# Retention, dilated attention and a product-key expert layer on one core: wider weight chunks, a looser interleaving, gate products on ScalarE and value sums by fp32 matmuls

## The chip, the cores and the metric

One Trainium2 chip, one of its cores. The metric is the time of one launch on the device, in microseconds (us); lower is better. All arithmetic is fp32.

## The reference

One decoder layer for a prompt of 1024 tokens and 8 sample tokens, D_MODEL = 1024. Cut to what matters here:

```python
sh1, sc1, gt1, sh2, sc2, gt2 = adaln(c, w_ada, b_ada)
h = rmsnorm(x, g_norm1) * (1 + sc1) + sh1
rq, rk, rv, rg, aq, ak, av = mixer_projections(h, w_in, g_qn, g_kn)   # 7 x 512 columns
o_ret, o_att, state = core(rq, rk, rv, aq, ak, av)                    # retention and dilated attention
x = x + gt1 * mixer_output(o_ret, rg, o_att, g_ret, w_out)
h2 = rmsnorm(x, g_norm2) * (1 + sc2) + sh2
x = x + gt2 * peer(h2, w_pq, sub_keys, peer_u, peer_v)

def peer(xb, ...):                       # per block of 128 tokens, 8 heads, 16 experts each
    qh = (xb @ w_pq).reshape(128, 8, 2, 64)
    sc = einsum('thcq,hckq->thck', qh, sub_keys)
    s1, i1 = top_k(sc[:, :, 0], 16); s2, i2 = top_k(sc[:, :, 1], 16)
    top_s, top_pos = top_k(s1[..., :, None] + s2[..., None, :], 16)   # of the 256 pairs
    g = softmax(top_s)
    u = peer_u[eidx]; a = gelu(einsum('thkd,td->thk', u, xb))
    return einsum('thk,thkd->td', g * a, peer_v[eidx])
```

Each token reads 8 x 16 = 128 rows of `peer_u` and of `peer_v`, 1024 numbers each.

## The kernel before

Three stages follow each other: `condition` (the modulation table from `w_ada`), `decode` (the sample tokens) and `layer` (the prompt). The change is almost all in `layer`, which works on T = 8 tiles of 128 tokens.

**The expert loop.** The rows of `peer_u` and `peer_v` lie side by side in one table `uv`, so a gather (L855, on GpSimd's queue) brings for each of 128 tokens one row of 8 KB into a slot of `ring`, which has 8 slots. A head has 16 slots' worth of experts, taken in 8 groups of two; n counts tile and head (64), q the group, so there are 512 steps j = 8n + q. In a step VectorE makes two dot products with the token's `h2` (L1395, into `dot`), ScalarE takes the Gelu of both (L965), VectorE multiplies by the gate and by the inverse of its sum (L1411, into `act_h`), ScalarE scales the two value rows in place (L968), and TensorE sums them into `psA`, transposed, by eight 128 x 128 matmuls in transpose mode for each slot (L1134). Its last one increments `s_free`, and with that the next two gathers may start (L866). When a tile is done, VectorE scales the transposed sum by gt2 (L1404), TensorE turns it back (L1128), VectorE adds the residual (L1417), and SP stores it. Beside that VectorE chooses the experts of head n + 2, an eighth of the work in each step (`choose_next`); TensorE makes the scores of head n + AHEAD, AHEAD = 4 (L1115).

**The front.** The norms, projections, retention, attention, output projection and queries of tile t + 1 are interleaved with the steps of tile t. Each engine has a generator `front`, whose pieces are separated by `yield when(t, o)`: `Pace` lets a piece run after step `when(t, o)` of the engine's own loop. For t of 2 and more, `when` is (t - 1) x 64 - 32 + o, with o up to 68; for t = 1 it is o // 2; tile 0 runs before the loop. Nothing but this order and semaphores places the work: each engine runs its stream in order.

The weights (7 x 512 columns of `w_in`, 1024 of `w_out`, 1024 of `w_pq`) are loaded again for each tile on SP's queue, as 22 chunks of 1 MB: all 1024 rows and CW = 256 columns, so runs of 1 KB. There are NB = 3 buffers; chunk i waits for product i - 3 (L741). A product (L986) is 8 fp32 matmuls of 256 columns; the profile records each fp32 matmul as two. SP's order within a tile is written out at L798 to L820: chunks, stores of keys and values, the y of tile t - 2, the load of x_mid, w_out chunks, rows of gt1 and norm 2, x of the next tile, w_pq chunks.

In attention, heads go in pairs, seven steps for a pair: scores (L1053), `att_max` (L1222), Exp (L922), `turn_probs` (L992), `att_weigh` (L1232), `weighted` (L1068).

## Time and profile before

| | us |
|---|---|
| median of 3 runs | 3926.5 (3908.2 to 3930.0) |
| the profiled execution | 3911.7 |
| its span | 3909.9 |
| before the first dot product of the loop | 432 |
| the expert loop, 512 steps | 3446 |

| engine | busy us | share |
|---|---|---|
| TensorE, matmul | 2641.9 | 68% |
| VectorE | 2331.0 | 60% |
| ScalarE | 1770.7 | 45% |
| GpSimd | 1122.8 | 29% |
| 16 DMA engines | 1373 MB, mean 351 GB/s | 91% |

Of the 1373 MB, 1084 are on the queue of the gathers and 287 on SP's. The granted clock of TensorE is 0.795 of 2.4 GHz in the mean; it has two levels, 1.2 and 2.4 GHz. In such a table a busy share is a mean over stages with different limits; a DMA share is the mean over the 16 engines, and can come out a little over 1. A time in the lists of instructions is from the span's start. PE is TensorE, DVE VectorE, ACT ScalarE, POOL GpSimd, SP the engine that issues most loads.

### The profile page before, as it was taken

How to read it: one execution, taken by the hardware profiler on the slowest of the kernel's cores; microseconds unless marked ns; L12 is line 12 of the kernel's file. 1: busy time of each engine (PE TensorE's matmuls, PEld its weight loads, DVE VectorE, ACT ScalarE, POOL GpSimd, SP SyncE). 2: the span in 40 equal slices, each digit the busy share in tenths (PEclk: the TensorE clock that was granted, in tenths of full speed). 3: DMA queues.
4: the chain of work that ended last, by engine and by line, in shares of the span. 5: the costliest groups of instructions: out<-in, count | busy, mean ns of one | idle time of the engine just before them, and what ended most of it. 6: DMA issues, size and time to landing. Idle time of an engine off the chain costs nothing.

```text
span 3909.9 us, 37947 instructions
## 1 busy us (share of the span) xinstructions
PE 2641.9 (68%) x13651; PEld 2177.5 (56%) x13651; DVE 2331.0 (60%) x5816; ACT 1770.7 (45%) x2366; POOL 1122.8 (29%) x1054
## 2 busy tenths in 40 slices
PE   8777575676666766676666776676756767655555
PEld 2236464575556655565555665566655656554543
DVE  0222545457765686557765676557755577576775
ACT  0101344445544554445544554545544465454553
POOL 0000222223422233223332233322322233243443
PEclk9888786788778787787788778887778878777787
DMA  7846797899999999899999999898989999899998
GB/s 270 284 150 195 297 334 272 310 377 359 414 355 379 359 402 405 310 387 354 413 369 361 350 400 383 329 385 340 382 331 366 359 367 378 326 421 418 415 415 331
DMA packets 383772, 1373.34 MB, mean 351 GB/s; under 512 B 35168, under 2 KB 215888, under 8 KB 250208
## 3 DMA queue, kind: packets, MB, share of 16 engines
q0 software_dynamic: 149072, 1083.68, 69.6%
q1 hardware_dynamic: 234512, 287.23, 21.6%
q8 instruction: 107, 1.75, 0.2%
q14 instruction: 81, 0.66, 0.0%
HBM read 1356.74 MB, written 14.09 MB: 351 GB/s over the span
## 4 chain that ended last, share of the span: by engine, by line
PE 32%; DMA 20%; DVE 19%; ACT 18%; issue 3%; POOL 1%; DVEq 0%; POOLq 0%
PE pairA L1134 15%; PE pairS L986 12%; ACT pr_ring L968 10%; DMA pr_ring<-uv,pr_expert 10%; DVE pr_ring L1395 9%; DMA pr_w<-w_in 4%; DMA pr_w<-w_out 3%; DMA pr_w<-w_pq 3%; PE pairT L992 2%; ACT L965 2%; DVE pr_act_h L1411 1%; PE pairS L1053 1%; ACT pr_act_h L965 1%; POOL pr_ring L855 1%; ACT pr_sp L922 1%
## 5 line engine op out<-in xcount | busy, mean ns | idle before, releaser
L1134 PE MATMUL pairA<-sb_ident,pr_ring 128*128 128x128 f32 x8192 | 1389.6, 341 | 1009.7 <-ACT pr_ring L968 1006.4
L1134 PEld LDWEIGHTS pairA<-sb_ident,pr_ring 128*128 128x128 f32 x8192 | 1251.8, 180 | 1156.4 <-ACT pr_ring L968 1125.2
L855 POOL DMA_INDIRECT pr_ring<-uv,pr_expert x1024 | 1099.7, 1074 | 2492.2 <-PE pairA L1134 2175.9
L1395 DVE CUSTOM_DVE_ANT_0 pr_ring<-pr_ring,pr_h 128x1024 f32<-128x1024 f32 x1024 | 1222.6, 1222 | 135.3 <-DMA pr_ring<-uv,pr_expert 118.1
L968 ACT ACTIVATE pr_ring<-pr_ring,pr_act_h 128x1024 f32<-128x1024 f32 x1024 | 1120.1, 1141 | 157.3 <-DVE pr_act_h L1411 157.3
L986 PE MATMUL pairS<-pr_w,pr_hT 128*128 128x256 f32 x2304 | 572.3, 407 | 101.9 <-DMA pr_w<-w_in 51.8
L965 ACT ACTIVATE pr_act_h<-pr_dot 128x2 f32<-128x2 f32 x512 | 104.6, 204 | 1111.1 <-DVE pr_dot L1395 1109.2
L986 PEld LDWEIGHTS pairS<-pr_w,pr_hT 128*128 128x128 f32 x2304 | 468.9, 208 | 177.3 <-DMA pr_w<-w_pq 46.3
L1411 DVE SCALAR_TENSOR_TENSOR pr_act_h<-pr_act_h,pr_gsum,pr_gate_h 128x2 f32<-128x2 f32 x512 | 113.2, 221 | 603.8 <-ACT pr_act_h L965 603.5
L986 PE MATMUL pairS<-pr_w,pr_turned 128*128 128x256 f32 x512 | 135.4, 426 | 51.9 <-DMA pr_w<-w_out 47.4
L965 ACT ACT_TABLE_LOAD x127 | 162.9, 1283 | 2.2
L986 PEld LDWEIGHTS pairS<-pr_w,pr_turned 128*128 128x128 f32 x512 | 109.5, 219 | 71.3 <-DMA pr_w<-w_out 48.8
L1053 PE MATMUL pairS<-pr_kTva,pr_turned 64*128 64x512 f32 (+3 forms) x192 | 95.9, 614 | 6.8 <-DVE pr_st L1224 6.8
L146 PE MATMUL pairT<-ad_w,ad_cT 128*9 128x512 f32 x192 | 86.5, 605 | 9.9 <-DMA ad_w<-w_ada 9.9
L1320 DVE TENSOR_TENSOR pr_qk<-pairS,pr_rows 128x512 f32<-128x512 f32 x16 | 11.1, 692 | 133.1 <-PE pairS L986 133.1
L1222 DVE CUSTOM_DVE_ANT_0 pr_sp<-pairS,pr_dist 128x128 f32<-128x128 f32 (+7 forms) x64 | 48.4, 757 | 63.5 <-PE pairS L1053 58.9
L1395 DVE DVE_READ_ACCUMULATOR2_ANT pr_dot<- 128x1 f32 x1024 | 84.3, 82 | 0.0
L958 ACT ACT_TABLE_LOAD x64 | 82.1, 1283 | 1.1
L1192 DVE COPY pr_qk<-pairS 128x512 f32<-128x512 f32 x16 | 11.1, 692 | 106.6 <-PE pairS L986 106.6
L1068 PE MATMUL bank<-pr_kTva,pr_pt 128*128 128x65 f32 x504 | 68.8, 285 | 3.0 <-DVE pr_pt L1232 3.0
L1068 PEld LDWEIGHTS bank<-pr_kTva,pr_pt 128*128 128x128 f32 x504 | 66.6, 206 | 7.0 <-DVE pr_pt L1232 5.6
L1338 DVE MAX8 pr_top<-pr_work 128x8 f32<-128x128 f32 (+2 forms) x195 | 65.7, 337 | 4.6
(276 smaller groups left out, 1965.2 us busy)
## 6 DMA issues: line engine op xcount, KB each, us to landing
pr_w<-w_in SPq DMA_DIRECT2D x112, 1024.0 KB, 14.8
pr_w<-w_out SPq DMA_DIRECT2D x32, 1024.0 KB, 26.3
pr_w<-w_pq SPq DMA_DIRECT2D x32, 1024.0 KB, 18.8
ad_w<-w_ada SPq DMA_DIRECT2D x12, 2048.0 KB, 7.9
pr_ring<-uv,pr_expert POOLq DMA_INDIRECT x1024, 9.7
de_w<-w_in SPq DMA_DIRECT2D x7, 2048.0 KB, 11.0
pr_rows<-h SPq DMA_DIRECT2D x16, 512.0 KB, 32.5
de_kv<-k_sel SPq DMA_DIRECT2D x4, 1024.0 KB, 11.8
```

Of the source, the lines that this page charges most:

```text
L146: last = pe.matmul(ps[c % 2][0:NC9, :], cT[:, k, :], w[c % WBUF][:, k, :], start=(k == 0), stop=(k == KT - 1))
L855: pool.indirect_dma_start(ring[r][:], None, a["uv"], bass.IndirectOffsetOnAxis(ap=index, axis=0)).then_inc(s_g[r], 16)
L958: act.activation(gate_h[u][:], delta[u][:], ACT.Exp, accum_out=gsum[u][:, 0:1]).then_inc(s_ge, 1)
L965: act.activation(act_h[:, c], dot[:, c], ACT.Gelu).then_inc(s_gelu, 1)
L968: last = act.activation(ring[s % RING][:, D:2 * D], ring[s % RING][:, D:2 * D], ACT.Identity, scale=act_h[:, s:s + 1])
L986: last = pe.matmul(psS[:, at:at + CW], lhs[:, k, :], w[i % NB][:, k, :], start=(k == 0), stop=(k == KT - 1))
L992: last = pe.transpose(psT[:, at + k * P:at + (k + 1) * P], src[:, k * P:(k + 1) * P], ident[:])
L1053: last = pe.matmul(psS[:, c], aqT[e, h // 2, :], kT[e, h // 2, c], start=True, stop=True)
L1068: last = pe.matmul(out, pt[:, k * P:(k + 1) * P], va[:, k, h * VA:(h + 1) * VA], start=(k == 0), stop=(k == t))
L1134: last = pe.matmul(psA[:, k * P:(k + 1) * P], ring[s % RING][:, D + k * P:D + (k + 1) * P], ident[:], start=(h == 0 and s == 0 and k % 4 = ...
L1395: last = dve.tensor_tensor_reduce(ring[r][:, 0:D], ring[r][:, 0:D], h2[t % 2][:], 1.0, 0.0, ALU.mult, ALU.add, dot[:, s:s + 1])
L1411: dve.scalar_tensor_tensor(out=act_h[:, c], in0=act_h[:, c], scalar=gsum[u][:, 1:2], in1=gate_h[u][:, c], op0=ALU.mult, op1=ALU.mult)\
```

## The change

- `when`: tile t starts 16 instead of 32 steps ahead of its predecessor's loop position, o runs to 59 instead of 68; for t = 1 it is o x 3 // 4. All offsets are new. Heads of the attention come singly, every two steps.
- Weight chunks are 512 rows by 512 columns (runs of 2 KB, still 1 MB); two chunks, one after the other, accumulate one product of 512 columns.
- ScalarE multiplies the Gelu by a gate that VectorE has already divided by its sum (`gates`), one column at a time, and then makes a diagonal tile `dg` from the identity for each slot (four of them, so it waits for the group two back). It no longer touches the ring.
- TensorE sums the value rows with two fp32 matmuls of 512 columns for each slot, diagonal tile as the stationary operand. The sum is no longer transposed, so the turning back and its two semaphores go; gt2 comes as a row, loaded on SP's queue for each tile into `sp[1]`.
- AHEAD is 3. `hit` and `cand` share a buffer.

Cut to its core:

```diff
-    AHEAD = 4
+    AHEAD = 3
+    LEAD = 16
+    NDG = 4
+    CK = KT // 2
     def when(t, o):
-        return -1 if t == 0 else o // 2 if t == 1 else (t - 1) * STEPS - STEPS // 2 + o
+        return -1 if t == 0 else o * 3 // 4 if t == 1 else (t - 1) * STEPS - LEAD + o
@@ SP
+                ks, half = slice(c % 2 * CK, c % 2 * CK + CK), (c - NIN) // 2 % 2
                 if c < NIN:
-                    at = ORDER[c // 2] * HW + (c % 2) * CW
-                    src = w_in[:, :, at:at + CW]
+                    src = w_in[:, ks, ORDER[c // 2] * HW:(ORDER[c // 2] + 1) * HW]
...
+            def load_gt2(t):
+                spq.wait_ge(s_T, 15 * t)
+                if t >= 3:
+                    spq.wait_ge(s_out, t - 2)
+                spq.dma_start(gt2row, a["h2"][3:4, :].to_broadcast([P, D])).then_inc(s_gt2, 16)
@@ ScalarE, expert loop
+                act.wait_ge(s_gn, n + 1)
                 for q in range(GROUPS):
                     act.activation(act_h[:, c], dot[:, c], ACT.Gelu).then_inc(s_gelu, 1)
-                    act.wait_ge(s_coef, n * GROUPS + q + 1)
+                    act.wait_ge(s_gelu, j + 1)
                     for s in range(q * GRP, q * GRP + GRP):
-                        last = act.activation(ring[s % RING][:, D:2 * D], ring[s % RING][:, D:2 * D], ACT.Identity,
-                                              scale=act_h[:, s:s + 1])
+                        last = act.activation(act_h[:, s:s + 1], act_h[:, s:s + 1], ACT.Identity, scale=gate_h[u][:, s:s + 1])
+                    last.then_inc(s_coef, 1)
+                    act.wait_ge(s_coef, j + 1)
+                    if j >= NDG // GRP:
+                        act.wait_ge(s_free, j - NDG // GRP + 1)
+                    for s in range(q * GRP, q * GRP + GRP):
+                        last = act.activation(dg[s % NDG][:], ident[:], ACT.Identity, scale=act_h[:, s:s + 1])
                     last.then_inc(s_dg, 1)
@@ TensorE, product and expert loop
-                for k in range(KT):
-                    last = pe.matmul(psS[:, at:at + CW], lhs[:, k, :], w[i % NB][:, k, :],
+                for j in range(CK):
+                    k = c % 2 * CK + j
+                    last = pe.matmul(psS[:, at:at + 512], lhs[:, k, :], w[i % NB][:, j, :],
                                      start=(k == 0), stop=(k == KT - 1))
...
-                        for k in range(KT):
-                            last = pe.matmul(psA[:, k * P:(k + 1) * P],
-                                             ring[s % RING][:, D + k * P:D + (k + 1) * P], ident[:],
-                                             start=(h == 0 and s == 0 and k % 4 == 0), stop=False, is_transpose=True,
+                        for half in range(2):
+                            c = slice(half * 512, half * 512 + 512)
+                            last = pe.matmul(psA[:, c], dg[s % NDG][:], ring[s % RING][:, D + c.start:D + c.stop],
+                                             start=(h == 0 and s == 0), stop=(h == HP - 1 and s == TOPK - 1),
@@ TensorE, attention (offsets of the other engines move alike)
-                    for pair in range(4):
-                        p = 23 + 7 * pair
...
+                    scores(0)
+                    for h in range(1, H + 2):
+                        if h < H:
+                            yield when(t, 20 + 2 * h)
+                            scores(h)
+                        yield when(t, 21 + 2 * h)
+                        if h >= 2:
+                            weighted(h - 2)
+                        if h <= H:
+                            turn_probs(h - 1)
@@ VectorE, expert loop
+            def gates(n):
+                u = n % 2
+                dve.wait_ge(s_ge, n + 1)
+                step(dve.reciprocal(gsum[u][:, 1:2], gsum[u][:, 0:1]))
+                dve.tensor_scalar(gate_h[u][:], gate_h[u][:], gsum[u][:, 1:2], None, ALU.mult).then_inc(s_gn, 1)
...
-                    dve.wait_ge(s_gelu, n * GROUPS + q + 1)
-                    dve.scalar_tensor_tensor(out=act_h[:, c], in0=act_h[:, c], scalar=gsum[u][:, 1:2],
-                                             in1=gate_h[u][:, c], op0=ALU.mult, op1=ALU.mult)\
-                       .then_inc(s_coef, 1)
                     if q == 0 and h == 0 and t >= 1:
+                        dve.wait_ge(s_free, n * GROUPS)
+                        dve.wait_ge(s_gt2, 16 * t)
                         dve.wait_ge(s_xmid, 16 * t)
-                        dve.wait_ge(s_yb, t)
+                        step(dve.tensor_tensor(psA[:], psA[:], gt2row, ALU.mult))
                         dve.tensor_tensor(xmid[:], psA[:], xmid[:], ALU.add).then_inc(s_out, 1)
```

The new offsets of the front, against the old: first norm on VectorE 1 (5); first turn on TensorE 1 (5) and its copy on ScalarE 3 (5); chunk c of `w_in` 3 + c (6 + c); copies of q and k on VectorE 6 and 8 (8 and 10); their second half 10 (12); retention scores 18 (21), their mask 20 (22), retention output 20 (23); attention 20 to 39 (23 to 52); mixed rows 41 (53, 54); `w_out` 43 to 46 (55 to 58); residual 46 and 48 (57 and 59); `h2` 50 (61, 62); `w_pq` 52 to 55 (63 to 66); last turn 57 (68).

## Rows read from the trace of the kernel before

**Rows 1.** The page, part 4: the chain that ended last, by engine.

```profile
PE 32%; DMA 20%; DVE 19%; ACT 18%; issue 3%; POOL 1%; DVEq 0%; POOLq 0%
```

**Rows 2.** Windows, one per loop tile: us, busy (count) per engine, clock, DMA share, GB/s.

```profile
core 0: us, PE busy (x) PEld busy (x) DVE busy (x) ACT busy (x) POOL busy (x), PEclk, DMA share, GB/s
432.00:956.00 524.00, 353.01 (x1851) 309.46 (x1852) 294.79 (x753) 236.46 (x319) 130.34 (x126) 0.79 0.89 331
956.00:1386.00 430.00, 290.43 (x1588) 256.53 (x1587) 279.99 (x709) 218.53 (x291) 138.75 (x129) 0.79 0.97 378
1386.00:1826.00 440.00, 296.04 (x1624) 261.45 (x1625) 282.34 (x712) 221.63 (x295) 133.27 (x129) 0.79 0.96 370
1826.00:2261.00 435.00, 300.74 (x1661) 266.31 (x1659) 285.16 (x715) 220.23 (x291) 133.97 (x129) 0.79 0.97 374
2261.00:2704.00 443.00, 302.76 (x1679) 266.62 (x1678) 285.53 (x711) 222.94 (x295) 136.87 (x128) 0.80 0.95 368
2704.00:3159.00 455.00, 318.25 (x1708) 277.92 (x1706) 287.28 (x711) 222.78 (x292) 133.09 (x128) 0.77 0.94 357
3159.00:3537.00 378.00, 243.12 (x1364) 214.65 (x1363) 267.29 (x670) 195.59 (x253) 140.37 (x126) 0.77 0.96 380
3537.00:3878.00 341.00, 188.63 (x1058) 167.31 (x1057) 240.89 (x597) 178.88 (x233) 148.27 (x128) 0.76 0.99 405
```

**Rows 3.** Windows: dense projections, gathers alone, and the conditioning stage.

```profile
2100.00:2200.00 100.00, 77.01 (x421) 68.34 (x420) 58.11 (x145) 45.19 (x60) 26.39 (x27) 0.86 1.03 383
3600.00:3700.00 100.00, 57.35 (x324) 50.73 (x324) 79.07 (x206) 54.08 (x70) 46.78 (x40) 0.77 1.01 418
20.00:110.00 90.00, 80.90 (x231) 19.59 (x228) 4.48 (x14) 7.94 (x13) 3.37 (x3) 0.96 0.69 244
```

**Rows 4.** DMA queues, 2100 to 2200 us: packets, MB, time as share.

```profile
q0 software_dynamic: 3696, 26.98, 68.0%
q1 hardware_dynamic: 11811, 11.29, 34.6%
```

**Rows 5.** Waits, 2261 to 2704 us: who waited for whom, total us, times, longest.

```profile
POOL pr_ring L855 <- PE pairA L1134: 286.1, 64, 17.8
DVE pr_act_h L1411 <- ACT pr_act_h L965: 84.2, 63, 10.4
```

**Rows 6.** Instructions in order of time (idle before), and the page's DMA issues.

```profile
2433.11 6.08 PE L986 MATMUL pairS<-pr_w,pr_turned 128*128 128x256 f32 x16 [12.13 <-DMA pr_w<-w_out]
2441.21 1.58 POOL L855 DMA_INDIRECT pr_ring<-uv,pr_expert  x1 [17.78 <-PE pairA L1134]
...
pr_w<-w_out SPq DMA_DIRECT2D x32, 1024.0 KB, 26.3
```

**Rows 7.** In order of time: two value groups, then a w_ada product of 512 columns.

```profile
2412.24 1.91 PE L1134 MATMUL pairA<-sb_ident,pr_ring 128*128 128x128 f32 x16
2231.12 3.67 PE L1134 MATMUL pairA<-sb_ident,pr_ring 128*128 128x128 f32 x16
48.25 7.03 PE L146 MATMUL pairT<-ad_w,ad_cT 128*9 128x512 f32 x16
```

**Rows 8.** In order of time: one step from its Gelu to its value group.

```profile
3604.94 0.20 ACT L965 ACTIVATE pr_act_h<-pr_dot 128x2 f32<-128x2 f32 x1 [2.29 <-DVE pr_dot L1395]
3605.18 0.22 DVE L1411 SCALAR_TENSOR_TENSOR pr_act_h<-pr_act_h,pr_gsum,pr_gate_h 128x2 f32<-128x2 f32 x1 [0.27 <-ACT pr_act_h L965]
...
3605.43 2.19 ACT L968 ACTIVATE pr_ring<-pr_ring,pr_act_h 128x1024 f32<-128x1024 f32 x2 [0.29 <-DVE pr_act_h L1411]
...
3607.68 2.75 PE L1134 MATMUL pairA<-sb_ident,pr_ring 128*128 128x128 f32 x16 [3.00 <-ACT pr_ring L968]
```

**Rows 9.** Groups by shape: short ScalarE operations.

```profile
L932 ACT ACTIVATE pr_st<-pr_st 128x1 f32<-128x1 f32 x8 | 1.6, 203 | 18.6 <-DVE pr_st L1324 18.5
L927 ACT ACTIVATE pr_turned<-pairT,pr_gretT 128x128 f32<-128x128 f32 x64 | 17.4, 383 | 38.2 <-PE pairT L992 38.2
```

**Rows 10.** Windows of L1134 alone: us, PE and PEld busy, clock, share, GB/s.

```profile
2261.00:2704.00 443.00, 169.49 (x1027) 152.79 (x1026) 0.80 0.95 368
```

More of the change, by code:

```diff
@@ L585, in sb @@
             return ctx.enter_context(nc.sbuf_tensor("pr_" + name, shape, dt))
-        w = [sb(f"w{i}", [P, KT, CW]) for i in range(NB)]
+        w = [sb(f"w{i}", [P, CK, 512]) for i in range(NB)]
         kTva = sb("kTva", [P, G * 1024 + T * VW])
@@ L625, in layer @@
         ring = [sb(f"ring{i}", [P, 2 * D]) for i in range(RING)]
+        dg = [sb(f"dg{i}", [P, P]) for i in range(NDG)]
         h2 = [sb(f"h2_{i}", [P, D]) for i in range(2)]
@@ L889, in front @@
                     last.then_inc(s_TA, 1)
-                    yield when(t, 10)
+                    yield when(t, 9)
                     act.wait_ge(s_var, 4 * t + 2)
@@ L940, in front @@
                                        ACT.Copy).then_inc(s_q, 1)
-                    yield when(t, 68)
+                    yield when(t, 59)
                     act.wait_ge(s_T, 15 * t + 15)
@@ L952, in _ @@
             pace.upto(-1)
+            def gates(n):
+                act.wait_ge(s_top, n + 1)
+                act.activation(gate_h[n % 2][:], delta[n % 2][:], ACT.Exp,
+                               accum_out=gsum[n % 2][:, 0:1]).then_inc(s_ge, 1)
             for n in range(AHEAD):
                 scores_out(n)
+            gates(0)
             for n in range(N):
                 u = n % 2
-                act.wait_ge(s_top, n + 1)
-                act.activation(gate_h[u][:], delta[u][:], ACT.Exp, accum_out=gsum[u][:, 0:1]).then_inc(s_ge, 1)
@@ new lines, in _ @@
+                    if j >= NDG // GRP:
+                        act.wait_ge(s_free, j - NDG // GRP + 1)
+                    for s in range(q * GRP, q * GRP + GRP):
+                        last = act.activation(dg[s % NDG][:], ident[:], ACT.Identity, scale=act_h[:, s:s + 1])
+                    last.then_inc(s_dg, 1)
+                    if q == 2 and n + 1 < N:
+                        gates(n + 1)
+                    if q == 2 and n == N - 1:
+                        act.wait_ge(s_tops, 1)
+                        act.activation(gate_s[:], delta_s[:], ACT.Exp, accum_out=gsum_s[:, 0:1]).then_inc(s_ges, 1)
@@ L996, in front @@
                 for t in range(T):
-                    keys = keys_of(t)
-                    yield when(t, 5)
+                    yield when(t, 1)
                     pe.wait_ge(s_xn, t + 1)
@@ L1003, in front @@
                     for c in range(NIN):
-                        yield when(t, 6 + c)
+                        yield when(t, 3 + c)
                         if c == 0:
@@ L1092, in front @@
                     for j in range(4):
-                        yield when(t, 55 + j)
+                        yield when(t, 43 + j)
                         if j == 0:
@@ L1097, in front @@
                         product(t, NIN + j, mixT)
-                    yield when(t, 62)
+                    yield when(t, 50)
                     pe.wait_ge(s_h2, t + 1)
@@ L1101, in front @@
                     for j in range(4):
-                        yield when(t, 63 + j)
+                        yield when(t, 52 + j)
                         if j == 0:
@@ L1106, in front @@
                         product(t, NIN + 4 + j, hT)
-                    yield when(t, 68)
+                    yield when(t, 57)
                     pe.wait_ge(s_q, 2 * t + 2)
@@ L1141, in _ @@
                     pace.upto(n * GROUPS + q)
-            pe.wait_ge(s_yT, T)
-            for k in range(KT):
-                last = pe.transpose(psA[:, k * P:(k + 1) * P], yT[:, k, :], ident[:])
-            last.then_inc(s_yb, 1)
             for b in range(B):
@@ L1187, in front @@
                     for j in range(2):
-                        yield when(t, 8 + 2 * j)
+                        yield when(t, 6 + 2 * j)
                         if j == 0 and t >= 1:
@@ L1210, in front @@
                                       ALU.mult).then_inc(s_evD, 1)
-                    yield when(t, 22)
+                    yield when(t, 20)
                     dve.wait_ge(s_rs, t + 1)
@@ L1386, in _ @@
                     choose_next(part, n)
+                if n == 0:
+                    gates(0)
             for n in range(N):
@@ L1419, in _ @@
                         choose_next(q, n + 2)
+                    if q == 4 and n + 1 < N:
+                        gates(n + 1)
                     if n == N - 2:
@@ L1424, in _ @@
                             dve.sem_inc(s_gts, 1)
-                    if n == N - 1 and q == 1:
+                    if n == N - 1 and q == 4:
                         dve.wait_ge(s_ges, 1)
```

153 lines of the change are left out of this document (57 added, 96 removed).

## The prediction

> **What bounds the kernel now.** I read the chain of work first [rows 1]: no engine holds more than a third of it, so no single engine is the bound; the work is handed round. The table by tile [rows 2] says what is full all the time: in the eight tiles of the expert loop (512 steps, 3446 us) the DMA engines are busy 89 to 99% of the time, TensorE 55 to 70%, VectorE some 65%, ScalarE some 50%. The bytes are fixed, 1 MB per gather and two gathers a step. Where nothing but gathers runs, the DMA share is 1.01 at 418 GB/s [rows 3], and the last tile, 64 such steps, takes 341 us, 5.3 us a step. So the loop is the time of its bytes plus the time in which the DMA engines have nothing to do. That second part is length times (1 - share) over the eight tiles: 57.6 + 12.9 + 17.6 + 13.1 + 22.2 + 27.3 + 15.1 + 3.4 = 169 us, a third of it in the first tile.
>
> Where it comes from: the queue of gathers waits 286 us in one tile for TensorE to free ring slots, VectorE waits 84 us there for the Gelu of a step before it may weigh it [rows 5], and stalls last one to three steps: at 2433 us TensorE had waited 12 us for a w_out chunk, and the next gather was then 17.8 us late [rows 6]. All engines run in order, so a wait for the next tile's attention or projections (the "front") also holds the expert step queued behind it. Before, a producer and its consumer on another engine are often one step apart, and VectorE cannot run ahead, since it waits for ScalarE in each step (L1411).
>
> **The change part by part.** The sum is made against the profiled execution: 3911.7 us (span 3909.9). The median of the runs is 3926.5, 14.8 more; the forecast is of the profiled kind.
>
> *Weight chunks.* Same bytes (176 chunks of 1.05 MB), but 2 KB runs instead of 1 KB. In the stretch of mixed traffic the weight queue moved 11.29 MB in 34.6% of 100 us, 326 GB/s [rows 4]; the conditioning stage, whose chunks already have 2 KB runs, shows 244 GB/s at a share of 0.69, that is 354 GB/s [rows 3]. A chunk then takes 2.96 instead of 3.22 us of DMA time, 176 x 0.26 = 45 us off. Bounds: nothing, if the two rates differ for other reasons; or the gathers' rate beside the weights, 26.98 MB in 68.0 us = 397 GB/s [rows 4], 2.64 us a chunk, 102 us off. I take 45: those rows have the same run length. On TensorE a product keeps its columns. Also a w_out chunk needs 26 us to land [rows 6] when eight 8 KB gathers share the engines; longer runs should give it a larger share of turns, which shortens that stall. I price this only in the idle time.
>
> The Trainium skill (DMA: Bandwidth & Descriptors, Specifications) puts the smallest transfer for line rate at 512 B. By that, 1 KB runs lose nothing and this term is zero instead of 45 us. The rows above (326 against 354 GB/s) speak against it; it is a rival below.
>
> *Value sums on TensorE.* Now a group of two slots is 16 transposes: 1.91 us at the full clock, 3.67 us at the half clock [rows 7]. After it is 4 fp32 matmuls with 512 moving columns. A product of 8 fp32 matmuls over 512 columns is 16 records in 7.03 us at the full clock [rows 7], 0.88 us each with what stands around it, so a group is 3.5 us at full, 7.0 at half clock: 1.6 us more a step, 820 us more TensorE work in all at full clock. It lies beside the DMA time. In the tile from 2261 us TensorE was busy 303 us [rows 2], 169 of them in these transposes [rows 10], so 134 us for the rest. After: 134 + 64 x 3.5 = 358 us at full clock; at the clock mean of that tile (0.80) the group is 4.4 and the tile 414 us. The tile's DMA time is 443 x 0.95 = 421 us now, some 416 after. TensorE so rises from 68% of the tile to between 86% and just under 100%: hidden, with a cover that is thin. In a dense projection stretch TensorE is busy 77 of 100 us [rows 3] with 13 groups in it; 13 x 1.6 = 21 us more gives 98.
>
> The clock therefore matters. With the array busy 81 of 90 us it was at 2.4 GHz nearly throughout (0.96); in the stretch of gathers alone, busy 57 of 100, the mean is 0.77, so it fell to 1.2 GHz for about half the time; in the dense stretch it was 0.86 [rows 3]. Busier means faster in all three, so I take a mean near 0.9: group 3.9 us, tile 384 us, under the DMA time.
>
> The Trainium skill (TensorE: Matmul & The Clock Gate, Part 4) says that transposes do not count as activity for the clock, so that they don't bring it to full. By that, real matmuls would hold the full clock and the tile would need 358 us of TensorE rather than 384, which leaves my sum as it is, since DMA sets it. The trace agrees only in part: with almost nothing but transposes the clock was still full about half the time.
>
> *ScalarE.* It no longer scales 1024 columns twice (2.19 us a step [rows 8]). It adds two weighings of one column, 0.20 us each [rows 9], and two diagonal tiles of 128 columns, each between 0.20 and 0.38 us [rows 9]; I take 0.35, so 1.1 us: 1.1 us less a step, off the bound. From the Gelu's start to TensorE's start are 2.7 us now [rows 8]; after 0.2 + 0.4 + 0.7 + gaps of 0.05 = 1.5. With TensorE's group the time from dot to free slot is 1.5 + 3.5 = 5.0 instead of 2.7 + 1.9 = 4.6 us at full clock, 8.5 instead of 6.4 at half. A gather lands late only when all eight slots are held; the ring covers four steps, 20 us, of which two gathers cost 5 in transfer, so 2 us more are covered when nothing else stalls. The new wait for a free diagonal tile is for two groups back; behind it on ScalarE stand the next Gelu and the front's copies, and it binds only if TensorE is a step late anyway. The gates' Exp and its table load move within the same sixteen slots: nothing.
>
> *VectorE.* It loses the weighing (0.22 us) and the wait before it, so dots run ahead as far as the ring allows. That is the largest looseness gained.
>
> *Schedule.* The front spans 59 instead of 68 steps, starts 16 instead of 32 steps ahead, and what VectorE or ScalarE waits for from TensorE is mostly two steps back instead of one, at about 5 us a step. The price: attention heads come every two steps instead of seven for two. For the last tiles that is near the limit of VectorE and TensorE, some 0.5 us a step over 18 steps, 10 us in one tile, bound 0 to 20; inside my idle term. On SP's queue the move takes the y store out of the way of the w_out chunks; the new gt2 load waits for a turn already done, and nothing queued behind it is due sooner. It adds 7 x 0.52 MB at 397 GB/s = 9 us.
>
> *Idle of the DMA engines.* Of 169 us the looser order, the uncoupled VectorE and earlier chunks can take between nothing and all but some 30. I take 90 away: over half, because waits in both directions are removed, but not most, since TensorE now recovers from a stall at 3.5 instead of 1.9 us a group. The tile boundary swaps 8 transposes and nothing else: -1.
>
> Sum: 3911.7 - 45 + 9 - 90 - 1 = 3785 us.
>
> **The rivals.**
> *A, less gain:* the stalls are only moved; idle stays 169: 3912 - 45 + 9 - 1 = 3875. For it: in-order engines and three weight buffers remain.
> *B, no change:* 1 KB runs lose nothing and idle stays: 3912 + 9 = 3921. Against it: 326 and 354 GB/s.
> *C, slower: TensorE becomes the bound.* It decides when rest plus groups exceed the DMA time: (416 - 134) / 64 = 4.4 us a group, a clock under 0.80 without any waits, or under 0.9 if TensorE also waits a tenth of the time. With clock 0.80 and a tenth of waiting a tile with a front is 414 / 0.9 = 460 us; against a mean of 440 now (tiles 2 to 6) that is +20 for six tiles, less nothing for the packets: 3912 + 120 = 4030. For it: 0.80 is today's clock and the dense stretch. Against: busier stretches had a higher clock.
> *D, more gain:* idle falls to 30 and chunks reach the gathers' rate: 3912 - 102 + 9 - 139 = 3680.
> *E, the change doesn't do what it says:* TensorE's group stays near today's or dots don't run ahead. The first is excluded by the rows of products; the second gives A.
>
> **How the numbers follow.** Forecast 0.45, A 0.20, B 0.08, C 0.17, D 0.10. The forecast's own range is 3740 to 3840. The range: from 3700, between forecast and D, to 3925, which takes in A and B and leaves out C. About 0.5% (20 us) is what a measurement of this kernel can tell from no change. Faster by more: forecast, A and D, 0.75; within: B and the edge of C, 0.10; slower: 0.15.
>
> **What would show it.** Right: DMA share 0.97 or more in the middle tiles; the weight queue above 345 GB/s; the value group at 3.5 us and a clock above 0.85; no VectorE wait for the Gelu. Wrong: TensorE busy over 95% with the gather queue waiting for it more than now (C); a clock still at 0.80; new waits of ScalarE for free diagonal tiles; a share that stays at 0.95 with the same stalls of w_out (A). The largest doubts are the clock and how much of the idle time goes.

## The result, and the profile after

Four runs of the changed kernel have a median of 3599.7 us (3592.4 to 3606.2), four of the kernel before 3917.3 us (3902.2 to 3930.0). The ratio is 0.919, with a 95% interval of 0.915 to 0.923: about 318 us less, where 127 to 141 (against the profiled run, or the median) were forecast, and 100 us below the lower end of the range. The profiled run of after took 3596.3 us, span 3594.5. Two executions among all those below lie apart from the others of their kernel, one of e6 (3894 us, at a clock of 0.72 where the others had 0.80) and one of e11 (8178 us), and are left out.

The page of after: busy time of each engine, clock and DMA share in 40 slices, the two queues (packets, MB, share), and the chain that ended last [rows 1].

```profile
PE 3068.0 (85%) x8083; PEld 1359.9 (38%) x8083; DVE 2257.3 (63%) x5368; ACT 1287.0 (36%) x3415; POOL 1159.5 (32%) x1055
...
PEclk9888799999999999999999999999999999998999
DMA  8736699999999999999999999999999999999997
...
q0 software_dynamic: 149104, 1083.69, 73.7%
q1 hardware_dynamic: 145408, 290.90, 21.9%
...
PE 40%; DMA 36%; DVE 7%; ACT 3%; issue 3%; POOL 2%; POOLq 0%; DVEq 0%; ACTq 0%
```

TensorE is now busy 85% of the span, where it was 68%, and still the kernel is faster. VectorE and ScalarE together have gone from 37% of the chain to 10%, and DMA from 20 to 36%. The weight queue moves 290.90 MB in 21.9% of 3594.5 us, 370 GB/s.

Windows of after, one per loop tile, with the columns of [rows 2]:

```profile
428.00:847.00 419.00, 374.03 (x948) 169.21 (x949) 275.86 (x672) 171.20 (x444) 134.18 (x124) 0.96 1.01 405
847.00:1248.00 401.00, 351.35 (x889) 158.38 (x888) 270.81 (x656) 157.96 (x422) 140.56 (x129) 0.95 1.01 407
1248.00:1650.00 402.00, 351.09 (x912) 159.45 (x911) 272.63 (x655) 158.91 (x422) 137.66 (x129) 0.96 1.00 404
1650.00:2050.00 400.00, 350.11 (x956) 163.35 (x955) 275.46 (x656) 159.60 (x422) 143.00 (x129) 0.98 1.01 408
2050.00:2451.00 401.00, 359.42 (x974) 168.31 (x973) 275.84 (x655) 161.00 (x422) 145.25 (x127) 0.95 1.00 404
2451.00:2852.00 401.00, 360.39 (x1003) 169.45 (x1002) 278.83 (x655) 161.70 (x422) 144.19 (x129) 0.97 1.01 407
2852.00:3220.00 368.00, 327.15 (x933) 153.60 (x931) 271.11 (x637) 151.61 (x402) 143.27 (x130) 0.98 1.01 408
3220.00:3560.00 340.00, 251.05 (x530) 98.72 (x530) 228.75 (x539) 113.04 (x359) 142.29 (x126) 0.97 0.99 405
```

Against [rows 2] every tile with a front is shorter, the first by 105 us, the others by 10 to 54; the last, where only gathers run, is unchanged (340 against 341 us). The share is 0.99 to 1.01 in every tile: the DMA engines hardly ever run dry. Tiles 2 to 6 are equal to 2 us, where before they ran from 430 to 455. The loop as a whole (first dot product to last value sum) went from 3446 to 3132 us; what lies before it, from 432 to 428.

Waits of after, 1650 to 2050 us (who waited for whom, total us, times, longest), to be read against [rows 5]:

```profile
POOL pr_ring L867 <- PE pairA L1148: 236.7, 64, 9.0
ACT pr_act_h L979 <- DVE pr_dot L1402: 211.1, 58, 8.7
DVE pr_ring L1402 <- DMA pr_ring<-uv,pr_expert: 92.8, 69, 2.8
```

The gather queue waits as often as before, 64 times, since it has only eight slots. What has changed is the longest in such a tile: 9.0 us instead of 17.8, so under two steps instead of over three. The ring holds the gathers of four steps; I read this as waits that the gathers already issued now cover, which no run shows by itself. VectorE's wait for the Gelu is gone, and the one in its place is for DMA, 92.8 us in 69 short waits: here VectorE is held up mostly by the data.

In order of time, one step of after, from its Gelu to its value group [rows 8]:

```profile
3333.57 0.20 ACT L979 ACTIVATE pr_act_h<-pr_dot 128x2 f32<-128x2 f32 x1 [0.60 <-DVE pr_dot L1402]
3333.81 0.48 ACT L982 ACTIVATE pr_act_h<-pr_act_h,pr_gate_h 128x1 f32<-128x1 f32 x2
3334.32 0.69 ACT L988 ACTIVATE pr_dg<-sb_ident,pr_act_h 128x128 f32<-128x128 f32 x2
3335.07 3.70 PE L1148 MATMUL pairA<-pr_ring,pr_dg 128*128 128x512 f32 x8 [1.27 <-ACT pr_dg L988]
```

The Gelu starts at 3333.57, TensorE at 3335.07: 1.5 us, then 3.70 us for the group.

**Where the 314 us of the loop came from.** The records of single packets, summed inside the loop and divided by 16 engines, split it (worked out from the trace of each kernel; the last column says how much of the loop no packet filled):

| | loop us | gather packets of 8 KB: mean ns, sum us | weight packets: mean ns, sum us | all packets us | idle us |
|---|---|---|---|---|---|
| before | 3446 | 327.9, 2679 | 1 KB: 49.4, 478 | 3275 | 171 |
| after | 3132 | 319.0, 2604 | 2 KB: 86.1, 421 | 3144 | -12 |

The terms: idle 183 us less, gathers 75 us less with the same bytes, weight packets 57 us less, 8 us more for packets of 4 KB (the gt2 rows), and the 7 us that are left in other packets. (Packets overlap a little, so that a full loop comes out just below zero.) The idle term and the gathers' 75 us are the surprise. The experiments first separate the parts of the change, then look for the cause of the 75 us, for what made the idle time go, and for how close TensorE now is.

### The profile page after: what moved, and what is told of

Read it like the earlier page. It is cut to its first block, busy times and chain, and to the rows that moved or that the text cites. A ratio compares the mean times of both kernels' runs of the same rounds, so it can differ in the third digit from the quotient of the medians.

```text
span 3594.5 us, 27927 instructions
## 1 busy us (share of the span) xinstructions
PE 3068.0 (85%) x8083; PEld 1359.9 (38%) x8083; DVE 2257.3 (63%) x5368; ACT 1287.0 (36%) x3415; POOL 1159.5 (32%) x1055
## 3 DMA queue, kind: packets, MB, share of 16 engines
q1 hardware_dynamic: 145408, 290.90, 21.9%
q8 instruction: 64, 1.05, 0.1%
## 4 chain that ended last, share of the span: by engine, by line
PE 40%; DMA 36%; DVE 7%; ACT 3%; issue 3%; POOL 2%; POOLq 0%; DVEq 0%; ACTq 0%
DMA pr_ring<-uv,pr_expert 26%; PE pairA L1148 24%; PE pairS L1011 14%; DMA pr_w<-w_in 9%; DVE pr_ring L1402 4%; POOL pr_ring L867 2%; ACT pr_dg L988 1%; PE pairT L1017 1%; PE bank L1092 1%; ACT pr_act_h L982 1%; PE pairS L1077 1%; DMA pr_w<-w_out 0%; DMA pr_ring<-uv,pr_expT 0%; ACT pr_act_h L979 0%; DVE pr_sp L1231 0%
## 5 line engine op out<-in xcount | busy, mean ns | idle before, releaser
L1148 PE MATMUL pairA<-pr_ring,pr_dg 128*128 128x512 f32 x4096 | 1939.1, 619 | 367.1 <-ACT pr_dg L988 364.3
L867 POOL DMA_INDIRECT pr_ring<-uv,pr_expert x1024 | 1136.9, 1110 | 2138.6 <-PE pairA L1148 1825.9
L1148 PEld LDWEIGHTS pairA<-pr_ring,pr_dg 128*128 128x128 f32 x4096 | 776.9, 196 | 1405.7 <-issue 864.8
L1011 PE MATMUL pairS<-pr_w,pr_hT 128*128 128x512 f32 x1152 | 540.8, 616 | 56.2 <-DMA pr_w<-w_in 50.9
L988 ACT ACTIVATE pr_dg<-sb_ident,pr_act_h 128x128 f32<-128x128 f32 x1024 | 355.0, 394 | 57.5 <-PE pairA L1148 41.5
L1011 PEld LDWEIGHTS pairS<-pr_w,pr_hT 128*128 128x128 f32 x1152 | 225.3, 198 | 345.4 <-issue 304.0
L982 ACT ACTIVATE pr_act_h<-pr_act_h,pr_gate_h 128x1 f32<-128x1 f32 x1024 | 245.8, 287 | 16.8
L1011 PE MATMUL pairS<-pr_w,pr_turned 128*128 128x512 f32 x256 | 118.6, 610 | 5.6 <-DMA pr_w<-w_out 3.3
L1011 PEld LDWEIGHTS pairS<-pr_w,pr_turned 128*128 128x128 f32 x256 | 49.8, 195 | 67.2 <-issue 59.8
L1338 DVE FIND_INDEX8 pr_pos<-pr_top,pr_work 128x8 uint32<-128x128 f32 (+2 forms) x195 | 64.2, 329 | 0.0
## 6 DMA issues: line engine op xcount, KB each, us to landing
pr_w<-w_out SPq DMA_DIRECT2D x32, 1024.0 KB, 20.4
pr_rows<-h SPq DMA_DIRECT2D x16, 512.0 KB, 12.3
```

Of the source, the lines that this page charges most:

```text
L867: pool.indirect_dma_start(ring[r][:], None, a["uv"], bass.IndirectOffsetOnAxis(ap=index, axis=0)).then_inc(s_g[r], 16)
L982: last = act.activation(act_h[:, s:s + 1], act_h[:, s:s + 1], ACT.Identity, scale=gate_h[u][:, s:s + 1])
L988: last = act.activation(dg[s % NDG][:], ident[:], ACT.Identity, scale=act_h[:, s:s + 1])
L1011: last = pe.matmul(psS[:, at:at + 512], lhs[:, k, :], w[i % NB][:, j, :], start=(k == 0), stop=(k == KT - 1))
L1148: last = pe.matmul(psA[:, c], dg[s % NDG][:], ring[s % RING][:, D + c.start:D + c.stop], start=(h == 0 and s == 0), stop=(h == HP - 1 and ...
```

## The experiments

Three parts can be done apart: **W**, the 2 KB chunks; **S**, the new offsets, AHEAD and the single attention heads; **M**, the new expert step, of which **G** is the gate product on ScalarE and **V** the value sum by diagonal tiles (with the gt2 row). Medians in us:

| | M not in | M in |
|---|---|---|
| neither | 3917 to 3934 (before) | 3828 (e7) |
| W | 3822 (e6) | 3779 (e9) |
| S | 3755 (e4) | 3661 (e1) |
| W and S | 3613 (e5) | 3600 (after) |

W and S with G alone give 3597 (e2), with V alone 3600 (e3).

**e1, all but the wide chunks.**

```diff
-                    src = w_in[:, ks, ORDER[c // 2] * HW:(ORDER[c // 2] + 1) * HW]
+                    src = w_in[:, :, at:at + CW]        # CW = 256, a product of 256 columns for each chunk
```

> The kernel after, with the weight chunks of before (all 1024 rows, 256 columns, runs of 1 KB). Of the 317 us that the change took, the traces put 61 us into the weight packets' own DMA time, 75 us into shorter gather packets (328 to 319 ns) and about 180 us into idle DMA time. Theory P (the 1 KB runs also slowed the gathers beside them): 3600 + 61 + 75 = 3736 us and gather packets of 328 ns again. Rival Q (ScalarE's reading and writing of the ring slowed the gathers): 3661 us and gather packets near 319 ns. If idle time comes back as well, it is over 3760.

3660.9 us, ratio 0.934 (0.928 to 0.940). The page's queue rows of e1:

```profile
q0 software_dynamic: 149104, 1083.69, 72.4%
q1 hardware_dynamic: 235520, 290.90, 23.2%
```

23.2% of its span against 21.9% of 3594.5: about 62 us, and the kernel is 61 us slower, as rival Q of the expectation had it. The price of short runs is just their packet time. The gathers beside them take 319.4 ns, as in after (319.0), so with the queue full the 1 KB runs don't lengthen the gathers.

**e2, the value sums by transposes again, all else as after.**

```diff
-                        last = act.activation(dg[s % NDG][:], ident[:], ACT.Identity, scale=act_h[:, s:s + 1])
+                        last = act.activation(ring[s % RING][:, D:2 * D], ring[s % RING][:, D:2 * D], ACT.Identity, scale=act_h[:, s:s + 1])
@@ TensorE
-                        for half in range(2): ...  # matmul with dg
+                        for k in range(KT): ...    # eight transposes, turned back at the end of the tile; no gt2 row
```

> The kernel after, with the value sum of before: ScalarE scales the value rows in the ring, TensorE sums them by transposes, gt2 is applied to the transposed sum; the gates' product stays on ScalarE. Theory Q: gather packets back to 328 ns, 3600 + 75 = 3675 us. Rival P: gather packets stay at 319 ns and the time within 20 us of 3600. A third theory, K (the clock: real matmuls keep the array at 2.4 GHz and so shorten the rest of TensorE's work): clock back to 0.80 and idle DMA time of 50 us or more with unchanged gather packets, 3650 to 3700 us.

3596.6 us (3579 to 3603), ratio 0.916 (0.910 to 0.923). The page of e2:

```profile
PE 2541.8 (71%) x12243; PEld 1789.4 (50%) x12243; DVE 2255.1 (63%) x5368; ACT 2046.3 (57%) x3415; POOL 1177.5 (33%) x1055
...
q0 software_dynamic: 149104, 1083.69, 73.4%
```

TensorE has 526 us less and ScalarE 759 us more than in after, and the time is the same (it also loads no gt2 row, some 8 us of packet time). With the order and the chunks of after, the form of the value sum is worth nothing. The gathers take 318.3 ns although ScalarE again reads and writes 1 MB of the ring in each step, so that traffic doesn't lengthen them either. The mean clock is 0.828 instead of 0.953, and that costs nothing here.

**e3, the gate product on VectorE again.**

```diff
+                    dve.wait_ge(s_gelu, n * GROUPS + q + 1)
+                    dve.tensor_tensor(act_h[:, c], act_h[:, c], gate_h[u][:, c], ALU.mult).then_inc(s_coef, 1)
```

> The kernel after, with the product of Gelu and gate back on VectorE, which so waits for ScalarE's Gelu in each step; all else as after. Theory D (uncoupling VectorE took away at least half of the idle time): 3600 + 80 or more, 3680 us and over. Rival S (the new offsets took it): under 3620 us.

3599.6 us, ratio 0.919 (0.913 to 0.925): no difference. VectorE waits for each Gelu as it did before, and the loop still has no idle time of the DMA engines. The coupling that I had called the largest looseness gained is worth nothing once the rest is in place.

**e4, the new order alone** (1 KB chunks, transposes and the gate product on VectorE, as before).

```diff
-        return -1 if t == 0 else o // 2 if t == 1 else (t - 1) * STEPS - STEPS // 2 + o
+        return -1 if t == 0 else o * 3 // 4 if t == 1 else (t - 1) * STEPS - LEAD + o   # and all new offsets
```

> The new offsets alone: the kernel after, with 1 KB runs, ScalarE scaling the ring, transposes and the gates' product on VectorE, so before's work in the new order. Theory S: most of the idle time goes, 3917 - 150 = 3767 us, weight and gather packets as before. Theory D: under 60 us go, 3860 us or more.

3754.8 us, ratio 0.957 (0.951 to 0.964): 168 us from placing the same work otherwise. Its first three tiles:

```profile
430.00:873.00 443.00, 302.37 (x1708) 265.77 (x1709) 283.47 (x734) 234.80 (x315) 130.56 (x124) 0.84 0.99 383
873.00:1299.00 426.00, 280.02 (x1581) 245.80 (x1581) 277.77 (x720) 222.29 (x294) 137.57 (x128) 0.79 0.97 380
1299.00:1728.00 429.00, 281.29 (x1624) 245.66 (x1623) 280.76 (x720) 223.37 (x294) 136.00 (x129) 0.81 0.96 378
```

The first tile falls from 524 to 443 us and its share rises from 0.89 to 0.99; the next two move by 4 and 11 us (430 and 440 before). Tiles 4 to 6 gain 14 to 32 us each, and tile 7 takes 400 us instead of 378. Idle is 80 us and a gather packet takes 322.3 ns.

**e5, wide chunks and the new order, with the old expert step** (e4 and the chunks of after).

> The kernel after with before's whole expert step (ScalarE scales the ring, transposes, gates' product on VectorE); 2 KB chunks and the new offsets stay. With 2 KB chunks the value sum alone or the gates' product alone could be undone at no cost; with 1 KB chunks both together cost 94 us. Theory R (either of the two gives the step enough slack, both undone leave ScalarE and TensorE late and the DMA queue runs dry): 3650 us or more, idle time of 40 us or more. Rival W (the wide chunks alone give the slack): within 20 us of 3600.

3612.9 us (3596.4 to 3619.2), ratio 0.922 (0.918 to 0.925): all but 13 of the 318 us, and even these 13 are within what runs of one kernel differ by. Loop 3135, no idle time, 319.2 ns. From e4 to e5 only the chunks change. The medians fall by 142 us; the profiled runs, 173 us apart, show the loop 171 us shorter: 56 are packet time of weights, 26 faster gather packets, 87 idle time. So with this order the wide chunks also take away the stalls that were left; that they do it by landing sooner (20.4 us instead of 29.4 for w_out) fits, but no run separates it.

**e6, the wide chunks alone**, in the kernel before.

> The kernel before, with 2 KB chunks alone. The sum of the prediction: 45 us less, 3878. If a chunk's faster landing (it waits behind gathers of 8 KB) also shortens the stalls: 3840 or less and idle time below 140 us. If the order alone sets the stalls: 3860 to 3885.

3821.9 us (3815.7 to 3834.7), ratio 0.974 (0.969 to 0.978): about 101 us by the medians, 77 between the two profiled runs. The profiled loop is 75 us shorter, of which 57 are the weight packets and 9 the gathers'. Idle is 161 us still, although the w_out chunks land in 20.2 us instead of the 26.3 of [rows 6]: in the old order their earlier landing takes away hardly any of it. The time is as in the second case of the expectation, the idle time is not.

**e7, the new expert step alone**, in the kernel before (gates on ScalarE, diagonal tiles, gt2 row in a free buffer).

> The kernel before, with the new expert step alone (gates' product on ScalarE, diagonal tiles, fp32 matmuls; gt2 as a row in another buffer), chunks of 1 KB and the old offsets. Theory D (VectorE uncoupled and ScalarE's short work give slack in any order): 3820 us or less. Theory S (the one-step distances of the old order hold the engines whatever the step costs): 3880 to 3930. Theory C of the prediction (TensorE's longer group costs time where the order is tight): over 3930.

3828.1 us, ratio 0.977 (0.973 to 0.980). By itself M is worth some 90 us, just short of what theory D asked for: idle falls from 171 to 88 us, a gather packet from 327.9 to 325.7 ns. Nearly all is in the tiles after the first (519 us against 524; the next five 420 to 431 against 430 to 455). So the new step does help as long as there are stalls; which of its two parts does it was not tested in this order.

**e9, all but the new order** (W and M in the kernel before).

> The kernel before with 2 KB chunks and the new expert step, in the old order: all of the change but the offsets. Each of the two alone took 90 us off (3828 and 3828). If what they take away is different idle time, the two add: 3917 - 95 - 95 = 3727 or less. If the old order's one-step distances hold a rest that neither touches: 3700 to 3780, with idle DMA time of 60 us or more. If the order doesn't matter once the step and the chunks are quicker: 3640 or less.

3778.6 us, ratio 0.963 (0.959 to 0.967). Its chain, and its first two tiles:

```profile
PE 52%; DMA 16%; DVE 13%; ACT 8%; issue 3%; POOL 1%; POOLq 0%; DVEq 0%; ACTq 0%
...
430.90:946.00 515.10, 425.65 (x1061) 194.28 (x1062) 283.77 (x696) 170.91 (x449) 134.24 (x126) 0.91 0.88 338
946.00:1364.00 418.00, 355.18 (x895) 160.10 (x894) 270.85 (x656) 147.99 (x415) 140.06 (x128) 0.95 0.98 390
```

Idle is 114 us, so the second case of the expectation holds. The order is worth 179 us on top of all else: 96 of them in the first tile (515 against 418 from first dot product to first dot product), where the share is 0.88, and 15 to 22 in each of the next five; in tile 7 it costs 8 (360 against 368).

**e10, the first front squeezed** to the density of before. Is the order's gain in the first tile only that its front is given 44 instead of 34 steps?

```diff
-        return -1 if t == 0 else o * 3 // 4 if t == 1 else (t - 1) * STEPS - LEAD + o
+        return -1 if t == 0 else o // 2 if t == 1 else (t - 1) * STEPS - LEAD + o
```

> The kernel after, with the front of tile 1 at the old density (two offsets a step instead of four in three steps); nothing else. The first loop tile fell from 524 to 418 us with the change, a third of the gain. If the looser first front gave that: 3650 or more. If the distances inside the front gave it: within 20 us of 3600.

The kernel leaves out that the queries of tile 0 must last until its last heads are scored: with the first front this early those of tile 1 overwrite them. The amount of work is unchanged. 3601.6 us, ratio 0.918 (0.914 to 0.922); first tile 422 us against 418. The density of the front is not it.

**e13 and e14, the distance between engines.** In after every front piece of VectorE and ScalarE one step earlier, nearer to what it waits for; in e9 one step later.

```diff
+    SHIFT = -1          # e13, in after;  +1 in e14, in the kernel of e9
+    def shifted(t, o):
+        return when(t, max(o + SHIFT, 0))
@@ ScalarE and VectorE, each piece of the front
-                yield when(t, o)
+                yield shifted(t, o)
```

> The kernel after, with every front piece of VectorE and ScalarE one step earlier and TensorE's where they are: what these two wait for from TensorE lies one step back, as in the old order, instead of two. Nothing else of the order changes. Theory S1 (the distance from producer to consumer is what the old order lacked): idle time comes back, 3680 us or more, above all in the first loop tile. Rival S2 (the later start, the shorter front or the tile's end at another offset gave the gain): within 25 us of 3600.

3630.7 us, ratio 0.924 (0.918 to 0.930): 31 us lost, 26 of them in the first tile (444 against 418). Between the two expectations, much nearer to S2.

> The old order with 2 KB chunks and the new expert step (3779 us), with every front piece of VectorE and ScalarE one step later, TensorE's where they are. S1: most of the rest of 180 us goes, 3700 us or less. S2: 3750 or more.

3668.4 us, ratio 0.935 (0.929 to 0.940): 110 us gained over e9 by one number, 66 of them in the first tile. Its windows and chain:

```profile
429.00:878.00 449.00, 398.81 (x1050) 184.87 (x1051) 283.67 (x691) 171.62 (x446) 131.05 (x124) 0.95 0.97 384
878.00:1287.00 409.00, 355.57 (x890) 162.13 (x889) 271.67 (x656) 150.22 (x417) 142.21 (x128) 0.94 0.99 398
...
PE 41%; DMA 33%; DVE 12%; issue 3%; POOL 3%; ACT 2%; POOLq 0%; DVEq 0%; ACTq 0%
```

The first tile's share goes from 0.88 to 0.97, and the chain has the make-up of after's. So one more offset between a producer on TensorE and its consumer brings 110 of the order's 179 us when it is added to the old order, and costs 31 when it is taken from the new one. What makes up the rest (the later start, the shorter span, single attention heads) was not separated.

The first tile holds most of both effects, and there `when` makes an offset half a step in the old order and three quarters in the new. Counting most pieces as one offset behind TensorE in the old order and two in the new, the distance in steps and the first tile's time are: e9 0.5, 515 us; e13 0.75, 444; e14 1.0, 449; e10 1.0, 422; after 1.5, 418. Nearly all is gained by about one whole step. In the next five tiles, where an offset is a step, going from one to two is worth 5 to 13 us each (e9 to e14), and going back costs at most 5 (after to e13).

**e8 and e11, how thin is TensorE's cover?** To after, one more matmul for each slot, with a stationary tile of zeros.

```diff
+                        pe.matmul(psA[:, 0:256], zt[:], ring[s % RING][:, D:D + 256], start=False, stop=False)   # 512 columns in e11
```

> The kernel after, with one more fp32 matmul of 256 columns for each slot (a tile of zeros as the stationary operand, so it adds nothing to the sum): the group on TensorE grows by 0.86 us at full clock, 440 us in all. If TensorE has cover left, within 20 us of 3600; if not, in the tiles with a front its work of 350 us a tile plus 55 exceeds the 400 of DMA and each gives at least 10 us: 3660 or more.

> As the run with 256 more columns a slot, with 512: the group is 5.2 us at full clock, so a step of gathers alone (5.1 us of DMA time) is TensorE's too. Rest 130 us a tile and 64 x 5.2 = 333 are 463 us against 400: TensorE is the bound, 6 x 60 + 40 = 400 us more at least, 4000 and over, with its clock full. If the time stays under 3800, the group is not what the steps wait for.

e8: 3652.7 us, ratio 0.931 (0.927 to 0.936), between its two expectations. e11: 3916.9 us, ratio 0.996 (0.993 to 1.000). TensorE and the chain of each page, e8 first:

```profile
PE 3409.3 (93%) x10115; PEld 1726.2 (47%) x10115; DVE 2257.6 (62%) x5368; ACT 1287.3 (35%) x3415; POOL 1160.0 (32%) x1056
...
PE 63%; DMA 19%; DVE 4%; ACT 3%; POOL 2%; issue 2%; POOLq 0%; DVEq 0%; ACTq 0%
```

```profile
PE 3784.5 (97%) x10115; PEld 1727.6 (44%) x10115; DVE 2254.4 (58%) x5368; ACT 1286.8 (33%) x3415; POOL 1131.4 (29%) x1056
...
PE 89%; DVE 1%; DMA 1%; ACT 1%; issue 1%; POOL 0%; POOLq 0%; DVEq 0%; ACTq 0%
```

The first 341 us more of busy TensorE cost 53 us; the next 375 us cost 264. At 93% TensorE holds 63% of the chain, and at 97% it is the bound. The expectation for e11 was 4000 us or more, 83 too high: it took 463 us for a tile with a front, and tiles 2 to 6 took 436 to 453. After, at 85%, stands one step before that edge, and the new value sum brought it there for nothing (e2).

**e12, the better balance.** e2 with w_out and w_pq in chunks of two k rows by 1024 columns, so runs of 4 KB.

```diff
-                    src = w_out[:, ks, half * 512:half * 512 + 512]
+                    src = w_out[:, k:k + 2, :]          # w_pq alike; the copies wait for the fourth chunk
```

> Meant to beat both: the kernel after with before's value sum (no gt2 row to load: 9 us of DMA time less), and the chunks of w_out and w_pq as 256 rows by 1024 columns, so runs of 4 KB (64 chunks at 401 instead of 381 GB/s: 9 us less); their consumers wait for the fourth chunk. The DMA engines being full all the time: 3600 - 18 = 3582 us. If the later consumers bring a stall: 3600 or more.

3582.0 us (3577 to 3592), ratio 0.913 (0.910 to 0.916), just the number expected; its median is the lowest of the study, 0.5% below after. That is no more than runs of one kernel differ by (e2, from which it is built, ranges from 3579 to 3603), but the packets agree: those of the loop sum to 3121 us, against 3135 in e2 and 3144 in after. From its page:

```profile
q0 software_dynamic: 149104, 1083.69, 73.7%
q1 hardware_dynamic: 128016, 287.23, 21.5%
```

## Why the prediction was right or wrong

**The weights, -45: right in kind, a little small.** 2 KB packets took 86.1 ns, 381 GB/s, in the loop, where I had taken the conditioning stage's 354; the term measured 57 us in the loop, and e1 gives 61. Rival B, by which 1 KB runs lose nothing, fell with that. The Trainium skill (DMA: Bandwidth & Descriptors, Specifications) puts the smallest transfer for line rate at 512 B, by which e1 and after would take the same time; the runs do not agree with it here.

**gt2, +9: right**, about 8 us.

**TensorE: right.** 3.70 us for a group against 3.5; in the tile from 1650 us TensorE was busy 350 us at a clock of 0.98, against 358 at full clock and 384 at 0.9. The cover held, and e8 shows that it was as thin as said. Rival C needed a clock of 0.80; busy stretches had a higher one, as [rows 3] showed.

**ScalarE: right.** 1.5 us from Gelu to TensorE, as worked out. The wait for a free diagonal tile ends last only 27 times in the 512 steps. The waits of after, whole run:

```profile
ACT pr_dg L988 <- PE pairA L1148: 41.5, 27, 5.0
```

41.5 us in all, beside work that hides them.

**VectorE's freedom from the Gelu: the rank was wrong.** "The largest looseness gained" is worth nothing in the finished kernel (e3). In the old order the new expert step as a whole takes some 90 us (e7); how much of that is this part was not tested.

**The idle term, -90 of 169: the step that failed, twice.** It measured 183 us less idle time and 75 us less in the gathers' own packets, 258 in all, against 90. First, how much there was to take. I summed length x (1 - share) and so took the packet time of before as fixed by the bytes. It was not. Where the queue runs dry the packets themselves are slower, so part of the dry time is booked as busy. The stretch of before from 600 to 700 us, inside the worst tile, shows it; window first, then the gathers' queue there, then the same queue from 3600 to 3700 us, where it is never dry:

```profile
600.00:700.00 100.00, 61.00 (x294) 52.79 (x294) 53.75 (x149) 44.43 (x62) 23.11 (x24) 0.72 0.78 288
...
q0 software_dynamic: 3558, 25.90, 70.0%
...
q0 software_dynamic: 5736, 41.78, 100.9%
```

25.90 MB in 70.0 us are 370 GB/s, 41.78 MB in 100.9 us are 414. Over the whole loop of before, in bins of 5 us, the mean gather packet took 375 ns or more where the share was under 0.5 (few packets, and the number moves with the place of the bins), some 360 from there to 0.8, 350 to 0.95, and 322 above. Bins with hardly any weight traffic give the same, so it is not the mix. Against 319 ns the bins under 0.95 hold some 50 of the 75 us; the rest lies in bins that count as full. Across the kernels the packet time mostly follows the idle time: 327.9 ns at 171 us idle (before), 326.5 at 161 (e6), 324.9 at 114 (e9), 322.3 at 80 (e4), 322.0 at 33 (e14), 321.1 at 8 (e13), 319.4, 319.2 and 319.0 at none (e1, e5, after). But e7, 325.7 at 88, and e8, 321.9 at 15, stand above that row, and e11 far above it: 337.7 at 148, with 331 even in bins over 0.95. TensorE is its bound, so its gather queue is held back in every step. So what lengthens the packets goes with a queue that is not kept full, and the idle time alone does not measure it. That this is the cause and no companion was not tested; of the other causes at hand, ScalarE's ring traffic and 1 KB runs, e2 and e1 found no effect in the new order. With the 75 us, idle was worth 171 + 75 = 246 us, not 169.

The rows that I had could have told it. The loop's bytes are length x GB/s over the eight windows of [rows 2], 1269 MB. 1024 gathers of 1.05 MB are 1074 of them; at the 418 GB/s of [rows 3] that is 2569 us, and the other 195 MB at 354 GB/s are 551: 3120 us, and with gt2 3129. The loop measured 3132. By that floor the kernel would have been 3912 - 3446 + 3129 = 3595 us; the profiled run took 3596. To meet it to 1 us is luck: in after the gathers' packets took 2604 us, not 2569, the others 540 and not 560, and packets overlap by 12. Nor did the rows say that 418, of gathers alone, was the rate to take; with the 397 GB/s of [rows 4], beside weights, the floor is 136 us higher. Still I used the saturated rate to name the bound, and the share to size it.

Second, how much of it would go. I said a little over half, since TensorE recovers more slowly from a stall with the longer group; all of it went. The parts are no sum: W, S and M alone take about 101, 168 and 95 us, but with the other two in place they are worth 61, 179 and 13. From e4 to e5 the wide chunks take 87 us of idle time away, from before to e6 only 10; so I read a stall as ending only when the last of its reasons does. And once the share is 1 there is nothing more for the other parts to take.

**The range.** Its lower end was between the forecast and rival D (3680). D let 30 us of idle time stand and had no slower packets in it, so even the most hopeful case lay 80 us above the result. The mechanism, a DMA-bound loop whose dry time is taken away, was the forecast's; the size of that one term was off, and its bound as well.

**The schedule's price**, 0 to 20 us in the last tiles: not seen in the two together, 401 and 368 us for tiles 6 and 7 against 455 and 378. In tile 7 alone the new order costs 8 us (e9 to after) or 22 (before to e4). Each front starts 16 steps later, so that more of the last one falls into tile 7; that this makes the difference was not tested.

## What to carry to other kernels

Where a queue is to be full, work out the floor from the bytes at the rate of a stretch in which it is full, never from the busy share: that share hides part of the dry time. Where engines run in order and their streams are interleaved by hand, put each consumer at least one whole step of the loop behind its producer, better two; one number was worth 110 us here (e14), most of it where the distance had been half a step. Judge it by the time and the idle DMA time and not by the longest wait of the gather queue: over the whole run that is 18.6 us in before and 12.3 in after, but 21.7 in e4, which is 168 us faster than before. And the gains of such parts don't add: once the queue never runs dry, a lighter engine is worth nothing (e2, e3), so the best use of what is left is to shorten what the queue itself carries (e12), and not to spend another engine's cover (e8).

## What the runs showed of the hardware

**Packets and run length.** The same queue beside the same 8 KB gathers: 1 KB runs 49.4 ns (332 GB/s), 2 KB runs 86.1 ns (381), 4 KB runs 161 to 164 ns when the queue is full (400 to 406), 8 KB gathers 318 to 319 ns then (411). A w_out chunk of 1 MB lands in 26 to 30 us with 1 KB runs (before, e1, e4, e7), in 18 to 21 with 2 KB (all others) and in 15.8 with 4 KB (e12):

```profile
pr_w<-w_out SPq DMA_DIRECT2D x32, 1024.0 KB, 15.8
```

So the length of a run also bears on how soon its transfer lands among longer ones: with nothing else changed 6 and 10 us sooner for 2 KB (before to e6, e1 to after), 5 for 4 KB (e2 to e12, whose copies also wait longer), where a chunk's packet time falls by 0.4 and 0.2 us.

**The packets of a queue that runs dry are slower**, 350 ns and more against 322, as told above.

**The clock.** With the same time and order, after had 0.98 and 0.97 of 2.4 GHz from 1650 to 2050 and from 3220 to 3560 us, the second with gathers alone; e2, with transposes for the value sums, had 0.82 and 0.73:

```profile
1650.00:2050.00 400.00, 290.18 (x1466) 218.24 (x1467) 273.97 (x654) 254.26 (x422) 142.12 (x127) 0.82 1.00 404
3220.00:3560.00 340.00, 195.84 (x1060) 173.61 (x1060) 231.10 (x548) 210.04 (x363) 154.09 (x127) 0.73 1.01 416
```

TensorE is also less busy there (196 against 251 of 340 us), so the runs do not tell the kind of work from its amount. The Trainium skill (TensorE: Matmul & The Clock Gate, Part 4) says that the full clock doesn't engage for transposes, which do not count as busy in the same way. The difference points that way, but 0.73 with hardly anything but transposes is a mean between the two levels, so the clock was full for a little under half of that stretch.
